# The states of the sample tokens formed by ScalarE and VectorE instead of by outer products on TensorE

**Trace summary.** One profiled execution on the slowest core, in us unless ns is written; L12 is line 12 of the kernel. 1 busy time (PEld: TensorE's weight loads), 2 busy tenths in 40 slices (PEclk: granted clock), 3 DMA queues, 4 the chain that ended last, 5 costly groups with the idle time before them and its releaser, 6 DMA issues.

```text
span 1165.6 us, 30910 instructions
## 1 busy us (share of the span) xinstructions
PE 1154.3 (99%) x12445; PEld 1035.0 (89%) x12445; DVE 1001.4 (86%) x1564; ACT 567.7 (49%) x821; POOL 69.4 (6%) x104
## 2 busy tenths in 40 slices
PE   8999999999999999999999999999999999999997
PEld 7888888888888899899998999989989999999886
DVE  6788799778867898998989989888899999998577
ACT  6545645654545744444444444444444444444544
POOL 2122310100000200000000000000000000000031
PEclk9999999999999999999999999999999999999999
DMA  7767876766566566666666666666666666667595
GB/s 254 233 206 208 237 208 198 233 193 190 181 212 198 177 217 194 197 193 213 209 196 194 196 213 206 200 192 195 216 194 205 211 206 199 200 212 227 178 230 150
DMA packets 198825, 238.07 MB, mean 204 GB/s; under 512 B 12682, under 2 KB 158449, under 8 KB 198480
## 3 DMA queue, kind: packets, MB, share of 16 engines
q1 hardware_dynamic: 192528, 222.13, 61.0%
q0 software_dynamic: 4864, 13.99, 4.2%
q10 hardware_dynamic: 1360, 0.92, 0.3%
HBM read 228.46 MB, written 9.01 MB: 204 GB/s over the span
## 4 chain that ended last, share of the span: by engine, by line
PE 92%; DVE 4%; DMA 2%; ACT 1%; issue 1%; SPq 0%; DVEq 0%; ACTq 0%
PE acc L2355 13%; PE acc L1957 10%; PE acc L1959 10%; PE acc L1961 10%; PE acc L2396 7%; PE acc L2358 6%; PE acc L2357 6%; PE acc L2336 6%; PE acc L2338 6%; PE wrk L2336 4%; PE wrk L2338 4%; PE acc L2399 2%; PE acc L2398 2%; DVE hl L997 2%; PE wrk L2114 1%; DMA raw<-in_w_in_dram 1%
## 5 line engine op out<-in xcount | busy, mean ns | idle before, releaser
L997 DVE SCALAR_TENSOR_TENSOR hl<-raw,hl 128x1024 f16<-128x1024 f32 x414 | 493.7, 1220 | 56.3 <-ACT hl L628 53.6
L628 ACT ACTIVATE hl<-raw 128x1024 f16<-128x1024 f32 x414 | 420.3, 1051 | 166.4 <-DMA raw<-in_w_down_dram 88.5
L2355 PE MATMUL acc<-nrm,hl 128*128 128x264 f16 x1344 | 274.8, 276 | 0.3 <-DVE tg L1501 0.3
L1959 PE MATMUL acc<-nrm,hl 128*128 128x264 f16 x920 | 253.9, 276 | 0.0
L1961 PE MATMUL acc<-nrm,hl 128*128 128x264 f16 x920 | 253.9, 276 | 0.0
L1957 PE MATMUL acc<-nrm,hl 128*128 128x264 f16 x920 | 253.9, 276 | 0.0
L2357 PE MATMUL acc<-nrm,hl 128*128 128x264 f16 x672 | 185.5, 276 | 0.0
L2358 PE MATMUL acc<-nrm,hl 128*128 128x264 f16 x672 | 185.5, 276 | 0.0
L2355 PEld LDWEIGHTS acc<-nrm,hl 128*128 128x128 f16 x1344 | 129.0, 98 | 18.1 <-DVE tg L1501 0.6
L2396 PE MATMUL acc<-big,hl 128*128 128x264 f16 x704 | 130.2, 276 | 0.0
L1957 PEld LDWEIGHTS acc<-nrm,hl 128*128 128x128 f16 x920 | 90.2, 98 | 13.3 <-issue 0.3
(11 more groups left out here) (493 smaller groups left out, 2246.6 us busy)
## 6 DMA issues: line engine op xcount, KB each, us to landing
raw<-in_w_gate_up_dram SPq DMA_DIRECT2D x168, 512.0 KB, 4.5
raw<-in_w_down_dram SPq DMA_DIRECT2D x88, 512.0 KB, 4.2
raw<-in_w_in_dram SPq DMA_DIRECT2D x80, 512.0 KB, 4.5
raw<-in_w_out_dram SPq DMA_DIRECT2D x32, 512.0 KB, 5.0
raw<-in_w_ple_gate_dram SPq DMA_DIRECT2D x32, 512.0 KB, 5.4
state<-in_state_hgrn_dram POOLq DMA_DIRECT2D x8, 512.0 KB, 7.3
out_new_hgrn_sample_dram<-state POOLq DMA_DIRECT2D x8, 512.0 KB, 5.4
raw<-in_w_gate_up_dram SPq DMA_DIRECT2D x16, 256.0 KB, 3.4
```

Of the source, the lines that this page charges most:

```text
L628: nc.scalar.activation(hi[:, st.hl_slot(j, half), :], raw[:, st.raw_slot(j), :], ACT.Copy, scale=WSCALE).then_inc(hi_done, 1)
L997: stt(lo[:, st.hl_slot(j, half), :], raw[:, st.raw_slot(j), :], WSCALE, hi[:, st.hl_slot(j, half), :], ALU.mult, ALU.subtract).then_inc(lo ...
L1959: mm(out, wh, x_lo[:, kt, :], start=False, stop=False)
L2355: mm(out, wh, n_hi[:, kt, :], start=jj == 0 and kk == 0, stop=False, skip_group_check=bool(up))
```

**Starting point.**

| what | value |
|---|---|
| time, median of 3 runs | 1168.5 us (1167.05 to 1168.92) |
| the profiled execution's own time | 1167.45 us |
| its span in the trace | 1165.6 us |
| TensorE matmuls busy, whole span | 1154.3 us (99%) |
| VectorE / ScalarE busy, whole span | 1001.4 us (86%) / 567.7 us (49%) |
| 90 to 120 us: TensorE, VectorE, ScalarE busy; DMA share | 30.00, 27.47, 16.68 us; 0.66 |
| 120 to 150 us | 30.00, 21.34, 19.82 us; 0.86 |
| 150 to 180 us | 30.00, 29.90, 13.26 us; 0.74 |
| 180 to 210 us | 30.00, 29.75, 18.30 us; 0.68 |
| 210 to 240 us | 30.00, 22.69, 18.94 us; 0.75 |
| L1207, VectorE, f*S + k^T v from PSUM | 64 instructions, 17.2 us busy |
| L1300, VectorE, s_lo | 8 instructions of 1.22 us |
| granted clock of TensorE, mean | 0.997 |

**Computes.**

```python
# _hgrn2_chunked, for one sample token (T = 1) of a head:
#   S_t = diag(f_t) S_(t-1) + k_t^T v_t,   o_t = S_t^T q_t,   k_t = 1 - f_t
h = h + concat(rmsnorm(o) * silu(g), pooled) @ w_out
h = h + (silu(gate) * up) @ w_down
h = h + sigmoid(h @ w_ple_gate) * e
```

**Patch.** TensorE no longer forms k^T v. Instead v of four heads is packed, turned once on TensorE (f32), copied out by ScalarE and written to memory by a DMA; a second DMA for each head reads its 8 rows of v back into all 128 partitions (512 KB). ScalarE multiplies the old state by f in place, four sample tokens at a time; VectorE adds k*v in one pass over SBUF. All of it is spread over other blocks than before, and the blocks of `s_hi`, `s_lo` and `os` move: the last `s_lo` of a pair is now written down one block ahead of that pair's `os`, where it was three. The diff, cut to its core:

```diff
-SAMPLE_AT = (26, 38, 50, 58)
-BUF_AT, U_LAST_AT, OSS_AT = 44, (73, 81), 71
-RMS_AT, ROOT_AT, SAMPLE_ROOT_AT = 64, 65, 72
-O_NORM_AT, O_MIX_AT, SAMPLE_MIX_AT = (66, 67, 69, 71), (68, 70, 72, 74), 75
+PART_AT = ((28, 29, 32, 33), (41, 42, 43, 44), (52, 53, 56, 57), (63, 64, 66, 67))
+ADD_AT = tuple((at[1] + 1, at[3] + 1) for at in PART_AT)
+S_HI_AT = ((36, 40), (46, 48), (59, 62), (67, 70))
+S_OUT_AT = (42, 50, 64, 72)
+ROWS_AT = (26, 51)
+BUF_AT, U_LAST_AT, OSS_AT = 44, (73, 81), 74
+RMS_AT, ROOT_AT, SAMPLE_ROOT_AT = 64, 65, 75
+O_NORM_AT, O_MIX_AT, SAMPLE_MIX_AT = (66, 67, 69, 71), (68, 70, 72, 74), 77
...
+X_ROWS, X_FIRST, X_LAST = 16, 24, 28
...
-    for _p in range(PAIRS):
-        _r = _b - SAMPLE_AT[_p]
-        if _r == 0:
-            JOBS += [(f"kv_{_p}", "act")]
-        elif _r in (2, 4):
-            JOBS += [(f"ou_{_p}_{_r - 2 + j}", "dve") for j in range(2)]
-        elif _r == 10:
-            JOBS += [(f"os_{_p}", "dve")]
+    if _b in ROWS_AT:
+        JOBS += [(f"vs_{ROWS_AT.index(_b)}", "act")]
+    if _b in S_OUT_AT:
+        JOBS += [(f"os_{S_OUT_AT.index(_b)}", "dve")]
...
+        vs_tok, vs_pack = xe[0:4 * NSAMP, 0:P], xe[:, P:P + 4 * NSAMP]
+        v_bc = [xe[:, n:n + 1024].rearrange("p (b v) -> p b v", b=NSAMP) for n in (3136, 2048)]
+        v_rows = nc.dram_tensor("v_rows", (QUADS, 4 * NSAMP, P), F32, kind="Internal").ap()
...
-            nc.gpsimd.memset(kv_wide[0], 0.0)
-            for n in range(2):
-                last = nc.gpsimd.memset(win[n][:, :, 0:WPAD], 0.0)
-            last.then_inc(zero_ready, 1)
+            nc.gpsimd.memset(scores[:, 0:2], 0.0).then_inc(zero_ready, 1)
...
+            def rows_written(c):
+
+                pool.wait_ge(drained["act"], drain_of(f"vs_{c}")[1])
+                pool.dma_start(v_rows[c], vs_tok).then_inc(vs_out, 16)
+
+            def rows_to_all(h):
+
+                n = NSAMP * P
+                src = bass.AP(v_rows.tensor, v_rows.offset + h * n, [[0, P], [1, n]])
+                pool.dma_start(v_bc[h % 2].rearrange("p b v -> p (b v)"), src).then_inc(v_bc_in[h % 2], 16)
+
+            x_blocks(range(BUF_BEHIND, X_ROWS))
+            rows_written(0)
+            x_blocks(range(X_ROWS, X_ROWS + 2))
+            pool.wait_ge(vs_out, 16)
+            rows_to_all(0)
+            rows_to_all(1)
+            x_blocks(range(X_ROWS + 2, X_FIRST))
             for p in range(PAIRS):
+                if p == 2:
+                    rows_written(1)
+                    pool.wait_ge(vs_out, 32)
+                    rows_to_all(4)
+                    rows_to_all(5)
                 for h in (2 * p, 2 * p + 1):
-                    pool.wait_ge(drained["dve"], drain_of(f"ou_{p}_3")[1])
+                    pool.wait_ge(state_new, h + 1)
                     pool.dma_start(io["new_hgrn_sample"][0, :, h, :, :].rearrange("b d v -> d b v"),
                                    state[:, h % 2, :, :]).then_inc(state_out[h % 2], 16)
+                    if p % 2 == 0:
+                        rows_to_all(h + 2)
+                    if h == 0:
+                        x_blocks(range(X_FIRST, X_LAST))
...
+            for n in range(2):
+                last = nc.gpsimd.memset(win[n][:, :, 0:WPAD], 0.0)
+            last.then_inc(zero_ready, 1)
...
-            def sample_part(p, r):
-
-                if r == 0:
-                    wait_job(f"kv_{p}")
-                    if p:
-                        wait_job(f"ou_{p - 1}_3")
-                    nc.scalar.activation(kv_smp, wrk[:, JOB[f"kv_{p}"] % JOB_BANKS, :].bitcast(F16)
-                                         .rearrange("p (s h j d) -> p s h j d", s=2, h=2, j=2), ACT.Copy)\
-                        .then_inc(drained["act"], 1)
-                elif r in (5, 6):
-                    h = 2 * p + r - 5
-                    act.wait_ge(drained["dve"], drain_of(f"ou_{p}_3")[1])
-                    if p:
-                        wait_job(f"os_{p - 1}")
-                    nc.scalar.activation(s_hi[h % 2], state[:, h % 2], ACT.Copy).then_inc(s_hi_ready, 1)
+            def value_rows(c):
+
+                wait_job(f"vs_{c}")
+                nc.scalar.activation(vs_tok, wrk[0:4 * NSAMP, JOB[f"vs_{c}"] % JOB_BANKS, 0:P], ACT.Copy)\
+                    .then_inc(drained["act"], 1)
+
+            def sample_part(p, n):
+
+                h = 2 * p + n // 2
+                act.wait_ge(state_in[h % 2], 16 * (p + 1))
+                act.wait_ge(acc_free, TPG * (3 * (p // 2) + 3))
+                for b in range(4 * (n % 2), 4 * (n % 2) + 4):
+                    s = state[:, h % 2, b, :]
+                    last = nc.scalar.activation(s, s, ACT.Copy, scale=f_all[:, h, SEQ + b:SEQ + b + 1])
+                if n % 2:
+                    last.then_inc(state_kept, 1)
+
+            def state_high(h):
+
+                act.wait_ge(state_new, h + 1)
+                if h > 1:
+                    wait_job(f"os_{h // 2 - 1}")
+                nc.scalar.activation(s_hi[h % 2], state[:, h % 2], ACT.Copy).then_inc(s_hi_ready, 1)
...
-            def pair_states(p, bs):
-
-                for h in range(2):
-                    dve.wait_ge(state_in[h], 16 * (p + 1))
-                for bb in bs:
-                    name = f"ou_{p}_{bb}"
-                    wait_job(name)
-                    for n in range(4):
-                        h, b = n // 2, 4 * (n % 2) + bb
-                        s = state[:, h, b, :]
-                        last = stt(s, s, f_all[:, 2 * p + h, SEQ + b:SEQ + b + 1], bank(name)[:, n * P:(n + 1) * P],
-                                   ALU.mult, ALU.add)
-                    drain(last, name)
+            def new_states(h):
+
+                dve.wait_ge(state_kept, h + 1)
+                dve.wait_ge(v_bc_in[h % 2], 16 * (h // 2 + 1))
+                for b in range(NSAMP):
+                    s = state[:, h % 2, b, :]
+                    last = stt(s, v_bc[h % 2][:, b, :], k_all[:, h, SEQ + b:SEQ + b + 1], s, ALU.mult, ALU.add)
+                last.then_inc(state_new, 1)
...
-                src = [x[:, hs, SEQ:TOK].unsqueeze(3).to_broadcast([P, 4, NSAMP, 2]) for x in (k_all, v_all)]
-                wide = [wide[:, n].rearrange("p (h b) r -> p h b r", h=4) for n in range(2)]
-                nc.vector.tensor_copy(wide[0][:, :, :, 0:2], src[0])
-                link(nc.vector.tensor_copy(wide[1][:, :, :, 0:4:2], src[1]))
-                tt(wide[0][:, :, :, 2:4], src[0], wide[0][:, :, :, 0:2], ALU.subtract)
-                tt(wide[1][:, :, :, 1:4:2], src[1], wide[1][:, :, :, 0:4:2], ALU.subtract).then_inc(kv4_ready, 1)
...
+            def sample_rest(p, b):
+
+                if b in ADD_AT[p]:
+                    new_states(2 * p + ADD_AT[p].index(b))
+                if b - 1 in S_HI_AT[p]:
+                    h = 2 * p + S_HI_AT[p].index(b - 1)
                     dve.wait_ge(s_hi_ready, h + 1)
                     tt(s_lo[h % 2], state[:, h % 2], s_hi[h % 2], ALU.subtract).then_inc(s_lo_ready, 1)
-                elif r == 10:
+                if b == S_OUT_AT[p]:
...
-            def sample_kv(p):
-
-                pe.wait_ge(kv4_ready, p // 2 + 1)
-                out = job(f"kv_{p}").bitcast(F16)
-                for n in range(8):
-                    at = 16 * (p % 2) + 4 * (n % 4)
-                    last = nc.tensor.transpose(out[:, n * P:(n + 1) * P],
-                                               kv_wide[p // 2][:, n // 4, at:at + 4, :].rearrange("p c r -> p (c r)"),
-                                               ident16[:])
-                    if n == 7:
-                        last.then_inc(job_done, 1)
-                    yield
+            def sample_values(c):
+
+                pe.wait_ge(vs_packed, c + 1)
+                out = job(f"vs_{c}")
+                nc.tensor.transpose(out[0:4 * NSAMP, 0:P], vs_pack, ident[:]).then_inc(job_done, 1)
+                yield
...
-            def outer(p, bs):
-
-                if bs[0] == 0:
-                    pe.wait_ge(drained["act"], drain_of(f"kv_{p}")[1])
-                for bb in bs:
-                    out = job(f"ou_{p}_{bb}")
-                    rows = slice(32 * bb, 32 * bb + 4)
-                    for n in range(4):
-                        last = mm(out[:, n * P:(n + 1) * P], kv_smp[rows, 0, n // 2, n % 2, :],
-                                  kv_smp[rows, 1, n // 2, n % 2, :], start=True, stop=True)
-                    last.then_inc(job_done, 1)
...
+            def sample_jobs(p, b):
+
+                if b == S_OUT_AT[p]:
```

More of the change, by code:

```diff
@@ L154 @@
 X_TURN_AT, X_LOAD_AT, PT_AT, CONST_AT = 42, 16, 16, 8
-X_FIRST = 27
+X_ROWS, X_FIRST, X_LAST = 16, 24, 28
 STATE_LOAD_AT, BUF_BEHIND = (10, 14), 14
@@ L308, in build @@
         sc16 = xe[:, 4160:5696].bitcast(F16).rearrange("p (n a h t) -> p n a h t", n=2, a=3, h=4)
-        kv_smp = xe[:, 0:512].bitcast(F16).rearrange("p (s h j d) -> p s h j d", s=2, h=2, j=2)
+        vs_tok, vs_pack = xe[0:4 * NSAMP, 0:P], xe[:, P:P + 4 * NSAMP]
```

(68 more changed lines are left out.)

**Effect.** The edit cost 1.3% of the run time.

The changed kernel takes 1184.1 us (median of 4 runs, 1182.84 to 1185.3); the kernel before took 1168.71 us in the same comparison (4 runs). The ratio is 1.0132, with a 95% interval of 1.0120 to 1.0144. That is 15.4 us more, outside the range that was forecast. The profiled execution of the changed kernel has a span of 1182.5 us, 16.9 us longer than the 1165.6 us of before.

A forecast was written before the change was run, and what follows sets the result against it. TensorE was taken to bound the kernel where the change acts, between 90 and 240 us. From 1168.5 us, 5.0 us of side work left and 1.5 us of waits came back: 1165.0 us, range 1161.8 to 1170.5.

The forecast's parts named there:

- What bounds the kernel: Between 90 and 240 us TensorE is busy for all of every 30 us, while ScalarE has over ten free.
- the side work that leaves TensorE: On TensorE: 32 f16 transposes save 1.8 us, eight outer-product groups 3.4, two f32 transposes cost about 0.2; net 5.0 us saved.
- I take 1.5 us in all: TensorE may wait for s_lo at block 42, 50 or 64; one wait lets VectorE catch up, 1.5 us in total.
- I expect none of this to reach TensorE directly: ScalarE's 64 multiplies, VectorE's 64 passes and GpSimd's 4 MB more don't delay TensorE, as weights are split four blocks ahead.
- The forecast's own case for a slower kernel: VectorE full, 150 to 210 us: waits of 2 to 3 us per pair, about 10 us in all, 1173.5 us; chance 0.18.

**Why the prediction was wrong.**

**What bounds the kernel: right; the side work that leaves TensorE: right in kind, perhaps too large.** It was forecast that TensorE sets the pace between 90 and 240 us and loses 5.0 us of transposes and outer products. No run measured this alone. The two profiles, with idle time and low clock taken off, leave some 3 us for it, and those of the variants 2.5 to 5.3 us. Nothing of the loss comes from there.

**The step that failed: "I take 1.5 us in all" for TensorE's waits.** The forecast had seen that VectorE's side work lags, and that TensorE may wait when only one block lies between `s_lo` (VectorE's low half of the new states) and `os` (the job in which TensorE multiplies with them). It then took one wait to let VectorE catch up, so that the others would be small. The changed kernel waits at all four pairs, 1.77, 4.29, 2.73 and 3.12 us, 11.9 us. These waits, and the lower clock behind them, are the main cause of the 15.4 us: 13.6 us more of idle time in all and 8.4 us of clock, less the few us of work that left. That the distance alone is enough for such a loss was shown by the kernel before with nothing changed but that distance, one block instead of three: 13.0 us of such waits, and 1189.6 us against 1167.4. It is not the only thing wrong with the changed kernel: with the distance put right there, the time fell from 1184.1 to 1178.4 us only, as other waits took the place of these.

The size of the waits could be read from the trace of before. The last `s_lo` of pair 1 ended 2.8 us ahead of a job that stood three blocks behind it. Bring the job two blocks of 3.3 us nearer, and `s_lo` is 3.8 us late, for that pair alone; with the distance alone changed in the kernel before, this wait was 3.4 us.

Why VectorE did not catch up: TensorE's wait gives VectorE time only until it needs another engine again. Behind the 4.29 us wait TensorE ran at half clock, its next side job came late, and VectorE stood idle for 4.23 us waiting for it; behind the 1.77 us wait it stood idle for 3.48 us in the same way. Shortly ahead of the other two waits VectorE had stood idle for ScalarE, 2.76 and 3.21 us. So it was not only VectorE's load that made `s_lo` late, but also the order in which the three engines wait for each other.

**The term that was missing: the clock.** The forecast put what a wait does to TensorE afterwards at nothing. Between 188 and 192 us, behind the 4.29 us wait, the granted clock is 0.50, its lower level of 1.2 GHz, and 0.69 in the next 4 us; from 196 us it is 1.00 again. Over 90 to 300 us the shortfalls of the clock make 8.4 us, 0.6 us for each of the 13.6 us of idle time. The Trainium skill (TensorE: Matmul & The Clock Gate, "What's actually happening") has it that the default state is the throttled one and activity releases it. The trace agrees: full clock up to the wait, matmuls 0.22 us apart behind it, 0.11 us again from 195 us on, with TensorE busy in between.

**"I expect none of this to reach TensorE directly": wrong as well, though hidden in the result.** This was said of the new steps on ScalarE, on VectorE and in memory. With `os` put two blocks later (and the last `s_lo` of pair 3 one block earlier), so that the waits before it were gone, the kernel still took 1178.4 us, 11.0 us over the kernel before. TensorE then waited 2.7 us for VectorE's eviction of an accumulator, behind adds that had waited 1.84 us for v rows from memory, and 5.2 us for ScalarE's eviction, behind jobs of the output normalisation that VectorE finished late, with pair 3's adds and `s_lo` ahead of them. Splitting weights four blocks ahead does not cover these: an eviction comes in order behind the side work, and TensorE stops until it is done. With six of the eight reads of v rows left out as well, the time was 1173.7 us, so the way through memory has a price of about 4.7 us. The other 6 us were not taken apart by a run of their own; the 4.5 us wait for ScalarE's eviction and the low clock behind it are what that trace shows. The 64 multiplies on ScalarE do not make them by themselves: with 16 instead of 64 the time was 1177.5 us. VectorE's adds have a part: with 8 instead of 64 of these too, it was 1168.4 us, and the wait for ScalarE's eviction was 2.4 us instead of 4.8.

**The forecast's own case for a slower kernel** had the right mechanism, waits that come back with each pair at 2 to 3 us each, and late states or v rows on top. Its 1173.5 us left out the clock and came out 10.6 us too low, and a slower kernel was given a chance of only 0.18.

**What to carry to other kernels.**

When side work is moved to another block, the distance between the step that makes a tile and the job of the bounding engine that reads it is a cost of its own. Read from the trace how long after its written block the making engine really comes to it, take that from the distance, and price what is left over as a wait for every time it occurs; don't count on catching up where that engine is busy for 29.9 of 30 us, or where it must itself wait for the other two. A wait of TensorE in an otherwise full stretch should be priced over its length, for the matmuls behind it may run at half clock for a while (here 13.6 us of idle time brought 8.4 us more). And what is freed on the bounding engine can be lost again if the evictions that this engine needs stand behind the moved work in another queue.

**What the runs showed of the hardware that was not expected.**

- A wait of only 1.77 us was followed by a lower clock: 0.69 of full speed in the 4 us behind it and 0.89 in the next 4. A wait of 2.7 us in the kernel with the far `os` (two blocks later) was followed by none (1.00 from 202 to 210 us). So the length of a wait did not alone decide it. In the kernel with the least arithmetic (16 multiplies, 8 adds) a wait of 2.8 us was followed by none either (1.00 from 200 to 212 us), and a shorter one of 2.4 us by 0.63 and 0.94 in the stretches of 4 us from 252 to 260 us.
- The time of one program goes with its clock: four executions of the kernel with the far `os` took 1174.8 us at a mean granted clock of 0.996, and 1177.8, 1179.0 and 1179.5 us at 0.992 to 0.993.
- The round trip of v through memory took 10 to 12 us: 16 KB out in 4.8 us, 512 KB back in 6.8 us (medians to landing), in a stretch with a block of weights every 3.4 us. In the kernel with the far `os` the write was issued at 189.33 us, and the adds that waited for the rows began at 199.45 us.
- 4 MB more of DMA hardly slowed the weights: 512 KB of `w_in` landed in 4.6 us, against 4.5 before (medians of 80).
